# A streaming encoder layer on 8 cores: where the first norm's factor is multiplied in, and in which order the projection starts

## The chip, the cores and the metric

One Trainium2 chip; the program runs on eight of its cores. There are no exchanges between cores. The metric is device microseconds of the slowest core.

## What is computed

One encoder layer for a prompt of 2048 tokens and for 32 new tokens of a running stream (the "tail"). Only the first part matters here:

```
h = x * rsqrt(mean(x^2) + eps) * norm1_g            # 1024 channels
z = h @ w_in                                         # one combined projection
fq, fk, fv, fl, gq, gk, gv, gg, gr = split(z)        # 512 512 512 8 256 256 512 16 512 columns
logf = log_sigmoid(fl + b_forget)                    # and its running sum
glog = log_sigmoid(gg @ w_gate2 + b_gate2) / 16      # and its running sum in pieces of 128
```

Forgetting attention (8 heads), gated linear attention (4 heads), the output projection, a SwiGLU and two more norms follow. Products of the projection are made in three passes of fp32r parts: an operand is split in a rounded high part and the rest, and high·high, high·low and low·high are added.

## The kernel before, in words

build_program runs three stages one after the other: project, attend and merge_and_ffn. Each is a block in which every engine has its own written-out queue, with semaphores between them, and all engines meet at its end. The change is in project alone (line 179 on).

Every core projects all 2080 tokens to keys, values, gates and the like, and only its own 260 tokens to queries. Tokens come in blocks: block 0 is the tail (32 tokens), blocks 1 to 4 have 512 tokens, block 5 has the core's own 260. x comes transposed, channels on partitions, in 8 groups of 128; a block's x comes in two halves of 256 tokens. The list XS (line 101) has these pieces: piece 0 is the tail, 1 and 2 are block 1, 3 and 4 block 2, and so on to 9, the own block.

A unit is one bank of PSUM: 24 products (8 channel groups by 3 passes). A "turned" unit (k, f, gk, and in block 5 q, gq, gr) has weights of 128 output channels (f: 40) as the stationary operand and the block's tokens as columns. A "rows" unit (v, gv) has 128 tokens stationary and 512 output channels as columns. A full block has 15 units: four k, f, two gk, four v, four gv; the tail has nine. UNITS (line 121) is the order; unit u goes to bank u mod 6 (RING), so TensorE waits before unit u for the output of unit u − 6. Bank 6 takes the norm's total, bank 7 the gate's product.

The norm of piece i, in its order over the engines:
- ScalarE squares it (square, line 412).
- VectorE adds the 8 channel groups with one reduction (sum_squares, line 536).
- TensorE adds over partitions by a product with ones (total, line 648): the sum stands in all 128 partitions, tokens in columns.
- ScalarE takes the root (root, line 416); VectorE the reciprocal, and multiplies x by g and by it in eight instructions of 256 columns, in place (scale, line 543).
- ScalarE rounds that to the high part of h (high_h, line 423); GpSimd subtracts for the low part (low_h, line 383). x has two slots; x_square lies on the memory of h_high.

Weights: 15 slots of the first wave (0 to 3 k, 4 f, 5 and 6 gk, 7 to 10 v, 11 to 14 gv), ten later ones for the own tokens. ScalarE rounds each (high_w, line 427), GpSimd (even) or VectorE (odd) subtracts (subtract_w, line 291).

Where things stand is written out by unit number. Each queue runs a loop over u and does in step u what belongs there; ScalarE and VectorE handle the output of unit u − 1 in step u (out, lines 431 and 556). ScalarE copies turned units from PSUM to a stage tile of four places and for keys first to k_parts; VectorE copies rows units and subtracts for the low part of keys. SP stores in step u what unit u − 2 left. Block b's x is loaded at load_at(b), the first unit of the block before; the norm of its half h follows at norm_at:

```
    return load_at(b) + 2 + 3 * h if b >= 2 else -1
SQUARE_AT = {norm_at(i): i for i in range(3, NXS)}
ROOT_AT = {norm_at(i) + 1: i for i in range(3, NXS)}
HIGH_AT = {norm_at(i) + 2: i for i in range(3, NXS)}
```

TensorE does total(i) right behind unit norm_at(i). The forget gate (fox_abs to fox_lo) follows unit f in steps 1 to 7, its values in zf, soft and cum (two buffers); the second gate (gate, gate_abs, gate_low, gate_soft, gate_sum) has its product behind units F + 2 and F + 4. Pieces 0, 1 and 2, weights 0 to 6 and the small inputs are handled ahead of the loop, in an order of their own on each queue; all of ScalarE, VectorE and TensorE wait there for c_in, the four small inputs.

## Time and profile before

| | |
|---|---|
| median of 3 runs | 1126.41 us (1120.55 to 1191.62) |
| the profiled execution's own time | 1125.54 us |
| its span on the slowest core (7) | 1124.0 us (other cores 1106.4 to 1123.3) |
| TensorE busy in that span | 936.1 us, 83% |
| VectorE, ScalarE, GpSimd busy | 498.2, 355.0, 244.0 us |
| first product of a unit | 38.46 us |
| last product of project | 469.38 us |

The span runs from the first to the last instruction of a core, and the time includes what lies around it (1.5 us here). Times in the rows are microseconds from the span's start.

### The profile page before, as it was taken

The numbers are of one execution on the slowest core, as the hardware profiler recorded it, in microseconds if no ns is written. First come the engines' busy times: TensorE is split into PE (matmuls) and PEld (weight loads), VectorE is DVE, ScalarE is ACT, GpSimd is POOL, SyncE is SP. The second block draws the span as 40 slices with busy tenths as digits, with TensorE's granted clock in tenths as the row PEclk, the third lists the DMA queues.
The fourth block names the chain that finished last, engine by engine and source line by source line (L and its number), as shares of the span: only waits on it lengthen the run. The fifth ranks groups of instructions, "written<-read, shape, count | busy, mean of one in ns | idle before, by whom it ended". The sixth has DMA issues, their size and how long they took to land. (4 is left out here: it accounts for less than half of the span.)

```text
span 1124.0 us, 16095 instructions; the slowest of 8 cores (1106.4 to 1124.0 us)
## 1 busy us (share of the span) xinstructions
PE 936.1 (83%) x5528; PEld 774.4 (69%) x5528; DVE 498.2 (44%) x798; ACT 355.0 (32%) x580; POOL 244.0 (22%) x117
## 2 busy tenths in 40 slices
PE   0699998999999999704589788988893879999995
PEld 0697686677678678701257576766673869999995
DVE  2831563542640371025665435344412457777422
ACT  2522221401421431120333434233311544444431
POOL 2440021200110120133222122222000414444440
PEclk9999999999999999955686689676665889999998
DMA  9113314213213524198963545620004626556611
GB/s 291 59 31 95 118 58 150 66 68 140 85 68 104 178 76 142 46 224 194 254 176 111 122 102 143 215 48 20 20 1 133 252 83 195 174 183 225 210 54 39
DMA packets 60975, 139.18 MB, mean 124 GB/s; under 512 B 10304, under 2 KB 29520, under 8 KB 55984
## 3 DMA queue, kind: packets, MB, share of 16 engines
q1 hardware_dynamic: 58432, 127.48, 38.0%
q10 hardware_dynamic: 2464, 10.66, 3.0%
q8 instruction: 47, 0.77, 0.3%
q14 instruction: 32, 0.26, 0.1%
HBM read 108.77 MB, written 29.35 MB: 123 GB/s over the span
## 5 line engine op out<-in xcount | busy, mean ns | idle before, releaser
L1860 PE MATMUL ps_ffn<-h,wsp_n 128*128 128x260 f32 x1056 | 130.3, 286 | 4.7 <-DVE h L1807 4.6
L1860 PEld LDWEIGHTS ps_ffn<-h,wsp_n 128*128 128x128 f32 x1056 | 129.6, 190 | 5.9 <-issue 5.8
L697 PE MATMUL ps_project<-h_high,w_high 128*128 128x512 f32 (+2 forms) x320 | 118.7, 371 | 2.0 <-POOL h_low L385 2.0
L1686 POOL TENSOR_TENSOR wsp_n<-wraw_n,wsp_n 128x1024 fp32r<-128x1024 f32 (+1 forms) x34 | 88.0, 2587 | 144.2 <-ACT wsp_n L1728 144.2
L697 PE MATMUL ps_project<-h_high,w_low 128*128 128x512 f32 (+2 forms) x320 | 117.2, 366 | 0.0
L697 PE MATMUL ps_project<-h_low,w_high 128*128 128x512 f32 (+2 forms) x320 | 116.8, 365 | 0.0
L1035 POOL TENSOR_TENSOR kx<-kx,kr 128x1024 f32<-128x1024 f32 (+1 forms) x27 | 61.5, 2283 | 223.9 <-ACT kx L1088 223.9
L697 PE MATMUL ps_project<-w_high,h_high 128*128 128x512 f32 (+1 forms) x272 | 107.1, 394 | 0.0
L385 POOL TENSOR_TENSOR h_low<-x_raw,h_high 128x2048 fp32r<-128x2048 f32 (+2 forms) x10 | 42.5, 4249 | 295.6 <-ACT h_high L425 295.6
L697 PE MATMUL ps_project<-w_low,h_high 128*128 128x512 f32 (+1 forms) x272 | 106.0, 390 | 0.0
L697 PE MATMUL ps_project<-w_high,h_low 128*128 128x512 f32 (+1 forms) x272 | 106.0, 390 | 0.0
L1728 ACT ACTIVATE wsp_n<-wraw_n 128x1024 fp32r<-128x1024 f32 (+1 forms) x68 | 76.9, 1133 | 52.5 <-PE ps_ffn L1860 52.3
L1435 PE MATMUL ps_attend<-ka,qa 128*128 128x512 f32 x48 | 29.7, 619 | 56.9 <-DVE qb L1170 34.3
L697 PEld LDWEIGHTS ps_project<-h_high,w_high 128*128 128x128 f32 x320 | 68.2, 213 | 10.9 <-issue 2.5
L697 PEld LDWEIGHTS ps_project<-h_low,w_high 128*128 128x128 f32 x320 | 68.4, 214 | 8.0
L697 PEld LDWEIGHTS ps_project<-h_high,w_low 128*128 128x128 f32 x320 | 68.0, 213 | 8.1
L1686 DVE TENSOR_TENSOR wsp_n<-wraw_n,wsp_n 128x1024 fp32r<-128x1024 f32 (+1 forms) x34 | 45.6, 1345 | 53.3 <-ACT wsp_n L1728 53.3
L1467 PE MATMUL ps_attend<-pt,va 128*64 128x256 f32 (+15 forms) x256 | 55.7, 362 | 15.9 <-DVE ot L1196 15.9
L1860 PE MATMUL ps_ffn<-a,wsp_n 128*128 128x260 f32 x528 | 65.7, 285 | 0.0
L1860 PEld LDWEIGHTS ps_ffn<-a,wsp_n 128*128 128x128 f32 x528 | 64.3, 188 | 0.4
L697 PEld LDWEIGHTS ps_project<-w_high,h_high 128*128 128x128 f32 (+1 forms) x272 | 49.8, 183 | 17.7 <-issue 6.1
L1789 DVE TENSOR_TENSOR a<-act_in,a 128x260 fp32r<-128x260 f32 x22 | 52.8, 2398 | 18.0 <-ACT a L1762 17.1
(196 smaller groups left out, 1537.7 us busy)
## 6 DMA issues: line engine op xcount, KB each, us to landing
w_raw<-in_w_in SPq DMA_DIRECT2D x24, 512.0 KB, 12.5
wraw_n<-in_w_gate SPq DMA_DIRECT2D x22, 512.0 KB, 3.5
wraw_n<-in_w_up SPq DMA_DIRECT2D x22, 512.0 KB, 5.0
wraw_n<-in_w_down SPq DMA_DIRECT2D x16, 704.0 KB, 4.7
x_raw<-in_x_all ACTq DMA_DIRECT2D x8, 1024.0 KB, 8.9
cache<-in_cache_k SPq DMA_DIRECT2D x8, 1024.0 KB, 13.5
cache<-in_cache_v SPq DMA_DIRECT2D x8, 1024.0 KB, 6.9
out_new_kT<-stage SPq DMA_DIRECT2D x16, 256.0 KB, 3.3
```

The source lines that it names most:

```text
L385: pool.tensor_tensor(xs_view(i, h_ring[LO]), xs_view(i, x_raw), xs_view(i, h_high).bitcast(F32), ALU.subtract).then_inc(h_lo, 1)
L697: last = pe.matmul(out, lhs, rhs, start=k == 0 and m == 0, stop=k == KD - 1 and m == 2)
L1035: pool.tensor_tensor(x, x, kr[:, b:b + 1, :, 0:n].to_broadcast([P, 2, 2, n]), ALU.mult).then_inc(kx_step, 1)
L1435: pe.matmul(out, qa[:, b, rows], ka[:, b, cols], start=True, stop=False)
L1467: last = pe.matmul(ps[0:HD, B_FO, first:OP], va[:, (h // 2) % 2, key, (h % 2) * HD:(h % 2 + 1) * HD], pt[:, m % 2, base + first:base + OP] ...
L1686: return e.tensor_tensor(wsp[:, t % SPLIT, LO, 0:k], wraw[:, t % RAW, 0:k], wsp[:, t % SPLIT, HI, 0:k].bitcast(F32), ALU.subtract)
L1728: act.activation(wsp[:, t % SPLIT, HI, 0:k], wraw[:, t % RAW, 0:k], ACT.Copy).then_inc(w_hi, 1)
L1789: dve.tensor_tensor(a2[:, LO, n], act_in[:, n % 2], a2[:, HI, n].bitcast(F32), ALU.subtract).then_inc(a_lo, 1)
L1860: last = pe.matmul(bank(t), wsp[:, t % SPLIT, w, k], rhs, start=i == 0 and k == 0 and m == 0, stop=(kind != "down" or i == 1) and k == dep ...
```

## The change

All of it is in project.
- high_h now rounds x·g in eight activations with g as a per-partition scale, straight from x; low_h moves to VectorE, as eight instructions x·g − high. The reciprocal root is kept as inv_row (tokens in columns, all partitions) and, new, inv_col (tokens on partitions). Turned units are multiplied by inv_row on VectorE when they leave PSUM, rows units by inv_col on ScalarE. Keys' high part is then made from the stage tile, not from PSUM, and their low part one step later.
- total makes inv_col's sums with one more product of one column for each tile of 128 tokens (not for the own block).
- The sum over 8 groups is three additions of halves; there is one x_square of 260 tokens, with memory of its own, and one ssum and rms.
- All weight splits are VectorE's; GpSimd only fills constants. Splits of weights 7 to 14 come two steps later.
- norm_at is two steps later, high_h and low_h stand with square, total one unit behind square's; the order of the first 16 units and of all that is ahead of the loop is new. g1 has its own semaphore and comes first, the other small inputs come behind the weights.
- cum has one buffer and a carry column, soft lies on kb_parts, and the gate's running sum is four scans of 128 columns where one scan used a row of resets (unreset).

The diff's core:

```diff
-UNITS = (turned_units(0) + turned_units(1) + rows_units(0) + rows_units(1)
+UNITS = (turned_units(0)[0:2] + turned_units(1, "k") + turned_units(0)[2:5] + turned_units(1, "gk") + turned_units(0, "gk")
+         + rows_units(0) + turned_units(1, "f") + rows_units(1)
          + [x for b in range(2, OWNB) for x in turned_units(b) + rows_units(b)]
          + [(kind, j, OWNB) for kind, j in SECOND_WAVE])
 NU = len(UNITS)
...
-    return load_at(b) + 2 + 3 * h if b >= 2 else -1
+    return load_at(b) + 4 + 3 * h if b >= 2 else -1
...
-HIGH_AT = {norm_at(i) + 2: i for i in range(3, NXS)}
+INVERT_AT = {norm_at(i) + 2: i for i in range(3, NXS)}
...
-W_AT = {i: 7 + i for i in range(NW1 - 7)}
+W_AT = {2 + i: 7 + i for i in range(NW1 - 7)}
...
-        with nc.sbuf_tensor("x_square", [P, 2, KD * BLK], F32) as x_square:
-            pass
+        x_square = sb("x_square", [P, KD * OWN])
...
+        def col_tiles(i):
+            b, h, n = XS[i]
+            return [] if b == OWNB else [(0, NEW)] if b == TAIL else [(0, P), (1, P)]
...
-            load_w(0)
-            sp.dma_start(g1[:], d["norm1_g"]).then_inc(c_in, 16)
+            sp.dma_start(g1[:], d["norm1_g"]).then_inc(g1_in, 16)
+            for s in range(NW1):
+                load_w(s)
             sp.dma_start(bg[:], d["b_gate2"]).then_inc(c_in, 16)
             sp.dma_start(bf[fox_rows], d["b_forget"]).then_inc(c_in, 16)
             sp.dma_start(wg2[:], d["w_gate2"]).then_inc(c_in, 16)
-            for s in range(1, NW1):
-                load_w(s)
...
-            def low_h(i):
-                pool.wait_ge(h_hi, i + 1)
-                pool.tensor_tensor(xs_view(i, h_ring[LO]), xs_view(i, x_raw), xs_view(i, h_high).bitcast(F32), ALU.subtract).then_inc(h_lo, 1)
-
...
-            subtract_w(pool, 6)
-            for u in range(NU):
-                if u in W_AT and W_AT[u] % 2 == 0:
-                    subtract_w(pool, W_AT[u])
-                if u in HIGH_AT:
-                    low_h(HIGH_AT[u])
...
-                act.activation(xs_view(i, x_square), xs_view(i, x_raw), ACT.Square).then_inc(squared, 1)
+                if i:
+                    act.wait_ge(summed, i)
+                act.activation(square_view(i), xs_view(i, x_raw), ACT.Square).then_inc(squared, 1)
+
+            def high_h(i):
+                slot_free(act, XS[i][0])
+                hi, x = xs_view(i, h_high), xs_view(i, x_raw)
+                for k in range(KD):
+                    last = act.activation(hi[:, k], x[:, k], ACT.Copy, scale=g1[:, k:k + 1])
+                last.then_inc(h_hi, 1)
...
-            def high_h(i):
-                act.wait_ge(scaled, i + 1)
-                act.activation(xs_view(i, h_high), xs_view(i, x_raw), ACT.Copy).then_inc(h_hi, 1)
+                if i:
+                    act.wait_ge(inverted, i)
+                last = act.activation(rms[:, 0:n], ps[:, B_NORM, 0:n], ACT.Sqrt, scale=1.0 / D, bias=eps[:])
+                if tiles:
+                    rows = tiles[0][1]
+                    last = act.activation(rms[0:rows, OWN:OWN + len(tiles)], ps[0:rows, B_NORM, OWN:OWN + len(tiles)], ACT.Sqrt,
+                                          scale=1.0 / D, bias=eps[0:rows])
+                last.then_inc(rooted, 1)
 
             def high_w(s):
...
+                    rows = shape_of(u)[0]
+                    act.wait_ge(unit_done, u + 1)
+                    act.wait_ge(inverted, last_xs(b) + 1)
                     wait_stage(act, u)
-                    dst = stage_of(u)
-                if UNITS[u] in KEYS:
+                    act.activation(stage_of(u), bank(u), ACT.Copy, scale=inv_col[0:rows, b % 2, j:j + 1]).then_inc(r_out, 1)
+                elif UNITS[u] in KEYS:
                     i = KEYS.index(UNITS[u])
+                    wait_out(act, u)
                     if i >= 2:
                         act.wait_ge(parts_stored[i % 2], 32 * (i // 2))
-                    act.activation(k_parts[:, i % 2, HI], bank(u), ACT.Copy).then_inc(key_hi, 1)
-                act.activation(dst, bank(u), ACT.Copy, scale=SCALE if kind == "q" else 1.0).then_inc(t_out, 1)
+                    act.activation(k_parts[:, i % 2, HI], stage_of(u), ACT.Copy).then_inc(key_hi, 1)
...
-            act.wait_ge(c_in, 64)
+            act.wait_ge(g1_in, 16)
             square(0)
+            high_h(0)
             high_w(0)
+            high_w(1)
+            square(1)
+            high_h(1)
             root(0)
-            high_w(1)
-            high_h(0)
-            square(1)
+            square(2)
+            high_h(2)
             high_w(2)
+            high_w(3)
             root(1)
-            square(2)
-            high_w(3)
-            high_h(1)
+            high_w(4)
             root(2)
-            high_w(4)
             high_w(5)
-            high_h(2)
             high_w(6)
+            act.wait_ge(c_in, 48)
             for u in range(NU):
                 if u in LOAD_X_AT:
                     load_x(LOAD_X_AT[u])
...
                     high_w(W_AT[u])
                 if u in SQUARE_AT:
                     square(SQUARE_AT[u])
...
+            def low_h(i):
+                dve.wait_ge(h_hi, i + 1)
+                lo, hi, x = xs_view(i, h_ring[LO]), xs_view(i, h_high).bitcast(F32), xs_view(i, x_raw)
+                for k in range(KD):
+                    last = dve.scalar_tensor_tensor(out=lo[:, k], in0=x[:, k], scalar=g1[:, k:k + 1], in1=hi[:, k],
+                                                    op0=ALU.mult, op1=ALU.subtract)
+                last.then_inc(h_lo, 1)
+
             def sum_squares(i):
...
-                dve.tensor_reduce(ssum[:, i % 2, 0:n], xs_view(i, x_square).rearrange("p k t -> p t k"), AX.X, ALU.add).then_inc(summed, 1)
-
-            def scale(i):
-                n = XS[i][2]
+                if i:
+                    dve.wait_ge(totaled, i)
+                x = square_view(i)
+                dve.tensor_tensor(x[:, 0:4], x[:, 0:4], x[:, 4:8], ALU.add).then_inc(halved, 1)
+                dve.wait_ge(halved, 2 * i + 1)
+                dve.tensor_tensor(x[:, 0:2], x[:, 0:2], x[:, 2:4], ALU.add).then_inc(halved, 1)
...
-                dve.reciprocal(inv[:, 0:n], rms[:, i % 2, 0:n]).then_inc(inverted, 1)
-                dve.wait_ge(inverted, i + 1)
-                x = xs_view(i, x_raw)
-                for k in range(KD):
-                    last = dve.scalar_tensor_tensor(out=x[:, k], in0=x[:, k], scalar=g1[:, k:k + 1], in1=inv[:, 0:n],
-                                                    op0=ALU.mult, op1=ALU.mult)
-                last.then_inc(scaled, 1)
+                if b >= 2:
+                    wait_out(dve, last_use(b - 2))
+                last = dve.reciprocal(inv_row[:, b % 2, HB * h:HB * h + n], rms[:, 0:n])
+                if tiles:
+                    rows = tiles[0][1]
+                    last = dve.reciprocal(inv_col[0:rows, b % 2, 2 * h:2 * h + len(tiles)], rms[0:rows, OWN:OWN + len(tiles)])
+                last.then_inc(inverted, 1)
...
+                dve.scalar_tensor_tensor(out=dst, in0=bank(u), scalar=SCALE if kind == "q" else 1.0, in1=inv_row[0:rows, b % 2, 0:n],
+                                         op0=ALU.mult, op1=ALU.mult).then_inc(t_out, 1)
...
-                dve.tensor_tensor_scan(pos[:, 0:n], unreset[:, 0:n], neg[:, 0:n], 0.0, ALU.mult, ALU.add).then_inc(g_sum, 1)
-
-            dve.wait_ge(c_in, 64)
+                for at in range(0, n, P):
+                    m = min(P, n)
+                    last = dve.tensor_tensor_scan(pos[:, at:at + m], ones[:, 0:1].to_broadcast([P, m]), neg[:, at:at + m], 0.0, ALU.mult, ALU.add)
+                last.then_inc(g_sum, 1)
+
+            dve.wait_ge(filled, 2)
+            dve.wait_ge(g1_in, 16)
+            low_h(0)
             sum_squares(0)
-            scale(0)
+            subtract_w(dve, 0)
             subtract_w(dve, 1)
+            invert(0)
+            low_h(1)
             sum_squares(1)
-            scale(1)
+            low_h(2)
+            subtract_w(dve, 2)
+            subtract_w(dve, 3)
+            invert(1)
             sum_squares(2)
-            subtract_w(dve, 3)
-            scale(2)
+            subtract_w(dve, 4)
+            invert(2)
             subtract_w(dve, 5)
+            subtract_w(dve, 6)
+            dve.wait_ge(c_in, 48)
             for u in range(NU):
-                if u in W_AT and W_AT[u] % 2:
+                if u:
+                    out(u - 1)
+                if u >= 2:
+                    low_keys(u - 2)
+                if u in W_AT:
                     subtract_w(dve, W_AT[u])
                 if u in SQUARE_AT:
+                    low_h(SQUARE_AT[u])
                     sum_squares(SQUARE_AT[u])
-                if u in ROOT_AT:
-                    scale(ROOT_AT[u])
-                if u:
-                    out(u - 1)
...
-                pe.matmul(ps[:, B_NORM, 0:n], ones[:], ssum[:, i % 2, 0:n], start=True, stop=True).then_inc(totaled, 1)
-
-            def wait_w(s):
-                pe.wait_ge(w_lo[s % 2], s // 2 + 1)
+                last = pe.matmul(ps[:, B_NORM, 0:n], ones[:], ssum[:, 0:n], start=True, stop=True)
+                for t, rows in tiles:
+                    last = pe.matmul(ps[0:rows, B_NORM, OWN + t:OWN + t + 1], ssum[:, P * t:P * t + rows], ones[:, 0:1], start=True, stop=True)
+                last.then_inc(totaled, 1)
...
-            for i in range(3):
-                total(i)
             for u in range(NU):
+                if u == F_AT[0]:
+                    pe.wait_ge(c_in, 48)
                 unit(u)
-                if u in SQUARE_AT:
-                    total(SQUARE_AT[u])
+                if u in (0, 3, 4):
+                    total({0: 0, 3: 1, 4: 2}[u])
+                if u - 1 in SQUARE_AT:
+                    total(SQUARE_AT[u - 1])
                 if u in GATE_AT:
                     gate(*GATE_AT[u])
```

## Rows read from the trace of the kernel before

**Rows 1.** The page: busy time by engine, and the granted clock in 40 slices

```profile
PE 936.1 (83%) x5528; PEld 774.4 (69%) x5528; DVE 498.2 (44%) x798; ACT 355.0 (32%) x580; POOL 244.0 (22%) x117
...
PEclk9999999999999999955686689676665889999998
```

**Rows 2.** Stretches: length, busy time by engine, PEclk, DMA share, GB/s

```profile
0.00:38.40 38.40, 2.36 (x6) 1.51 (x7) 17.40 (x23) 12.17 (x12) 9.03 (x12) 1.00 0.79 254
38.40:71.10 32.70, 32.70 (x171) 32.57 (x169) 21.45 (x15) 14.47 (x22) 21.83 (x7) 1.00 0.02 4
71.10:172.20 101.10, 99.19 (x421) 73.86 (x420) 38.76 (x54) 24.87 (x36) 11.57 (x3) 1.00 0.27 84
172.20:440.90 268.70, 259.76 (x1103) 202.55 (x1104) 108.60 (x119) 72.09 (x90) 31.07 (x8) 0.99 0.33 110
```

**Rows 3.** TensorE's waits until 440 us, then those of the first 60 us

```profile
PE ps_project L653 <- DVE ssum L541: 44.9, 8, 16.8
...
  PE ps_project L653: 36.0, 3
```

**Rows 4.** The opening in the order of time: start, length, engine, line

```profile
15.90 1.04 ACT L429 ACTIVATE w_high<-w_raw 128x1024 fp32r<-128x1024 f32 x1
...
20.55 1.21 DVE L293 TENSOR_TENSOR w_low<-w_raw,w_high 128x1024 fp32r<-128x1024 f32 x1
...
21.04 1.89 ACT L414 ACTIVATE x_square<-x_raw 128x2048 f32<-128x2048 f32 x1
...
30.74 3.25 DVE L552 SCALAR_TENSOR_TENSOR x_raw<-x_raw,g,inv 128x256 f32<-128x256 f32 x8
...
50.77 10.39 DVE L293 TENSOR_TENSOR w_low<-w_raw,w_high 128x1024 fp32r<-128x1024 f32 x3 [2.87 <-ACT w_high L429]
```

**Rows 5.** Loads of x: issue, and time from issue to landing

```profile
L410 ACTq DMA_DIRECT2D x_raw<-in_x_all x2: 443/447/451, 1.5 to 2.0; - x2
...
DMA to landing us min/median/max: 4.5/6.6/8.6
```

**Rows 6.** One total of the loop: ScalarE, VectorE, TensorE in turn

```profile
185.25 0.60 ACT L448 ACTIVATE k_parts<-ps_project 128x512 fp32r<-128x512 f32 x1 [4.35 <-PE ps_project L697]
...
186.22 1.92 ACT L414 ACTIVATE x_square<-x_raw 128x2048 f32<-128x2048 f32 x1
...
188.31 3.73 DVE L541 TENSOR_REDUCE ssum<-x_square 128x256 f32<-128x2048 f32 x1 [6.55 <-ACT x_square L414]
...
192.29 0.67 PE L653 MATMUL ps_project<-ssum,ones 128*128 128x256 f32 x2 [1.82 <-DVE ssum L541]
192.63 0.56 PE L697 MATMUL ps_project<-h_high,w_high 128*128 128x512 f32 x1
```

**Rows 7.** A gate: its product, then gate_abs on ScalarE

```profile
216.90 1.12 PE L706 MATMUL ps_project<-zf,wg 16*128 16x512 f32 x2
...
219.10 0.69 ACT L478 ACTIVATE pos<-ps_project,bg 128x512 f32<-128x512 f32 x1 [4.23 <-DVE neg L603]
```

**Rows 8.** Groups by shape until 470 us; last, eight copies elsewhere

```profile
L485 ACT ACTIVATE pos<-pos,ones 128x512 f32<-128x512 f32 x8 | 5.8, 724 | 0.7
...
L483 ACT ACTIVATE pos<-pos 128x512 f32<-128x512 f32 x8 | 5.0, 629 | 0.5 <-ACT pos L478 0.3
...
L421 ACT ACTIVATE rms<-ps_project,eps 128x256 f32<-128x256 f32 x8 | 3.8, 474 | 17.6 <-PE ps_project L653 17.6
...
L552 DVE SCALAR_TENSOR_TENSOR x_raw<-x_raw,g,inv 128x256 f32<-128x256 f32 x64 | 26.0, 478 | 0.8
...
L548 DVE RECIPROCAL inv<-rms 128x256 f32<-128x256 f32 x8 | 14.0, 1751 | 15.3 <-ACT rms L421 15.3
...
L566 DVE TENSOR_TENSOR k_parts<-stage,k_parts 128x512 fp32r<-128x512 f32 x16 | 10.9, 688 | 37.0 <-ACT stage L449 37.0
...
871.69 2.57 ACT L1744 ACTIVATE m<-mraw 128x260 fp32r<-128x260 f32 x8
```

**Rows 9.** TensorE around its hole at 172 us

```profile
172.26 0.47 PE L697 MATMUL ps_project<-h_high,w_high 128*128 128x512 f32 x1 [1.97 <-POOL h_low L385]
...
174.12 0.63 PE L697 MATMUL ps_project<-h_low,w_high 128*128 128x512 f32 x1
174.54 0.63 PE L697 MATMUL ps_project<-h_high,w_low 128*128 128x512 f32 x1
...
188.73 0.39 PE L697 MATMUL ps_project<-h_high,w_low 128*128 128x512 f32 x1
188.96 0.39 PE L697 MATMUL ps_project<-h_high,w_high 128*128 128x512 f32 x1
```

## What the change does to the time: a prediction

> **What bounds the kernel now.** I read the page first, for the engine that is busy most and for its clock [rows 1]: TensorE is busy 83% of the span, no other engine over 44%. The stretches of the span come next [rows 2]. The change touches only the first stage, which ends at about 470 us, so the rest (654 us) should only move along. In that stage the reader is to see two things: until 38.4 us TensorE does almost nothing (2.36 us), and from there on it is full but for short holes. So the stage's time is the start of packed matmuls, plus their work, plus the holes. In the list of TensorE's waits [rows 3] nearly all holes belong to one thing, the matmul that totals the squares (line 653) and waits for VectorE's sum: 44.9 us, of which 36.0 in the opening (three waits) and 8.9 in the loop (five waits); a sixth hole of 1.97 us waits for GpSimd's low half of h [rows 9]. So the loop has 10.9 us of holes. I then followed the opening and one loop step in the order of time [rows 4 to 7].
>
> **The opening.** Now all of the norm's chain stands ahead of the first product. In the new order a product needs only x·g, split; so tail units k0 and k1 come first, then the four key units of block 1. I lay the queues out with durations of rows.
> Landing: x's two halves are issued at 1.5 and 2.0 us and land at most 8.6 us later, about 8 and 10.6 us [rows 5]. The second weight now shares the engines with them; 2.2 MB of x and two weights of 0.5 MB, at the mean 254 GB/s of the opening [rows 2], end at about 13 us. I take 12.7; it could be 10.6 (x's own landing) or 14.3, when ScalarE started in this run.
> ScalarE: split of weight 1 (1.05) from 12.7, square of x half 0 (1.89, starts 1.85 apart) [rows 4], eight pieces of h_high, root. How long a piece is no row shows: the nearest is eight 260-column copies, 2.57 us together, with no pointer operand [rows 8]. A pointer as bias made an activation of the same shape 0.72 and not 0.63 us [rows 8]. I take 0.32 + 0.09 = 0.41 a piece, 3.3 us for eight (bounds 2.57 and, at the 0.47 us of the root's row without overlap, 3.8). One copy of 2048 columns takes 1.91 now, so that edit costs 1.4 us each time. The Trainium skill, page ScalarE: Activation LUTs, section What ACT_TABLE_LOAD costs, puts a fixed 186 ns on each activation and about 93 ns on each pointer operand, with 93 ns of overlap between neighbours; that speaks against cutting one operation in eight, and would make the eight 3.2 us, the sum 0.2 us or less better per chain. This trace's pointer rows (0.72 beside 0.63) agree on the pointer.
> So: 12.7, 13.7, 15.5, h_high half 0 at 18.8, root 0 at 19.1; VectorE inverts by 19.75, low half of h in eight pieces 3.25 (the eight scaling pieces of now have that shape [rows 4]) to 23.0, sum of squares to 25.5. The sum is now three additions of 1024, 512 and 256 columns: 1.21, 0.69 and 0.42 plus two short waits, 2.55 for the reduction's 3.73 [rows 4, 6, 8] (the 0.42 is my estimate from the first two). Square 2 has to wait for it, as there is one x_square: to 27.5, h_high to 30.8, low half to 34.2. The first full unit can start at 34.4. Tail units k0 and k1 run from about 12.5 to 23, in idle time.
> Gains: 38.4 − 34.4 = 4.0, and two tail units that are no longer in the packed part. All seven tail units take 32.7 us now [rows 2]: six of 128 rows of weights and the narrow f; 5.1 each. Two are 10.2 us.
> Losses here: totals 1 and 2 move into the packed part, 0.34 each with a pause (0.9 for both). Behind unit 3 there is a ring: total 1, root 1, invert 1 (1.75 [rows 8]), sum 2, total 2. It takes 6.75 us, unit 4 covers 6.3: 0.45. Then weights 4, 5, 6 and invert 2 stand ahead of VectorE's first output, and unit 6 needs the bank of unit 0: 0.4. Together 0.8 us (0 to 3). All weight splits on VectorE cost nothing: alone one takes 1.21 us [rows 4], while three beside GpSimd's work took 10.39; from unit 5 to unit 13 VectorE has 16 us of work and TensorE over 40 us to do.
>
> **Edits that I cost at nothing.** Small loads: g goes first on SP's queue, where weight 0 now stands, so that load starts 0.4 us later and is not needed before 8 us; bg, bf and w_gate2 move behind all fifteen weights, whose loads are done by 38.4 us (no data moves from there to 71, [rows 2]), and ScalarE and VectorE wait for them at about 57 us, TensorE at unit 8, about 68. Without that cover each microsecond of lateness would count. The splits of the row weights come two steps later, and unit 13, which needs the first of them, comes at about 95 us. x for block 2 is asked for one unit earlier. The output of a turned unit now waits for its block's factor: in the loop that is made at step 9 of the block before, 27 us ahead. What it would hold is VectorE's queue and with it the bank ring; six banks are 27 us of product time. The forget gate's single cum with a carry column, soft laid on kb_parts (its wait is for a store made half a block before), and four scans of 128 in place of one with a reset row (1.5 us for 1.2) lie on VectorE beside products, with nothing of TensorE's behind them for five units. The last outputs move from ScalarE to VectorE at the same size: the stage's end keeps its length. Bound for all of these: 0 to 1.5 us of loss; no gain, since none is waited for now.
>
> **The loop.** Removed: scaling x (3.25 us twice a block) and the waits of h on it. Added: low h on VectorE, outputs by either factor (one instruction for one, 0.7 us for 0.6), column totals. VectorE has some 32 us of work for each block's 82 us of TensorE, so no engine becomes full. What counts is again the chain to the total. Now: unit end T, ScalarE's two key copies, square from T+1.35, reduction, total at T+7.4, after one unit (5.45): 1.8 us of hole ([rows 6], where T is some 0.35 ahead of k_parts, 184.9). After: the total stands two units behind (10.9 us), but the chain has grown: VectorE's output to T+1.15, ScalarE's high key copy, square T+1.8 to 3.65, h_high to 7.05, low h to 10.4, sum to 12.95, total at T+13.2. Hole 2.3 us, three times (blocks 3, 4 and the own one). At the other place square waits behind gate_abs, which starts 2.3 us after T ([rows 7], where T is just ahead of the gate's product, 216.8): total at T+14.35, TensorE ready at T+12.05 (one gate more): 2.3, twice. In block 1 ScalarE copies rows and has no keys: 1.5 and 0.45. Sum 13.4 for 10.9 of now (with the 1.97, whose cover is now: low h at T+9.6, needed at T+10.9). Loss 2.5 (bounds: gain 10.9 when it fits; loss 13 when pieces don't overlap).
> Column totals: 8 halves of 2 tiles, each an f32 product of one column with its own 128-wide weights. No row shows one. The pair of passes of the row total delays the next product by 0.34 [rows 6]; a column has less data and as much weight load: 0.25 a tile, 0.5 a half, 4.0 in all (1.7 to 5.4, at 0.11 and 0.34 a tile).
> **The clock.** The tail units start a matmul each 0.21 us, and the first full unit after them still at 0.43, as in [rows 9], before it falls to 0.227: they never ran at the 2.4 GHz level, though the granted clock reads 1.00 there. After, five tail units follow full ones, in two groups, so each group starts fast. In [rows 9] a hole began at 170.3 and the slow spacing was there by 174.1, under 3.8 us later; I take 3.3 us at double pace, a gain of 3.3 for each group, and two more slow restarts of full units of 2.0 us (ten matmuls 0.2 us late each). +2.6 in all; bounds −4.0 (slow from the first) and +11.0 (fast all through, no restarts).
> **Sum**: 4.0 + 10.2 − 0.9 − 0.8 − 2.5 − 4.0 + 2.6 = 8.6 us. The profiled execution took 1125.5 us (span 1124.0), 0.9 under the median of the three runs (1126.4), so it stands for them. 1125.5 − 8.6 = 1117.
>
> **Rivals.** *Tail units keep the fast clock* (0.20): 11.0 instead of 2.6, so 1108.5. For it: a product for them is issued without any hole. Against: 33 us of them did not raise the clock [rows 2].
> *The holes of the loop go* (0.10): if the chain is 2.3 us shorter (faster pieces, early x), 13.4 back: 1104. For: twice the distance. Against: five steps in a row, each with its row.
> *The opening does not move* (0.10), the change not doing what it says: weight 1 or g lands late, or a wait I take as met holds ScalarE four us; full units from 38.4, 1121.
> *The chain outgrows its two units* (0.13), the other side: h_high 3.8, low h 3.8 (0.478 each, as the scaling pieces last [rows 8]), the additions no faster than the reduction's 3.75: 2.3 more in each of seven places, 16 us, and holes of over 4 us drop the clock in five more places than the two of now (2.0 each): 26, so 1143. It decides from 1.2 us more per hole, where the gain of 8.6 is gone. Against: each overlap is in the rows.
>
> **The numbers.** My forecast has 0.47. 2% (22.5 us) is about what a measurement of this kernel can tell: under 1103.9 is faster, over 1148.9 slower. Half of the second rival, some of the first and a little of mine are below: 0.13. A third of the last is above: 0.04. The range takes in the first and third rival whole, and half of the last: 1103 to 1132. Alone, mine has 1112 to 1123.
>
> **What would show it.** Unit 2 (a 512-column product) at 34 us; two tail units by 23 us; 0.41 us per piece of h_high; sums of 2.55; seven waits for the sum in the loop, five of them 2.3 us; the stage's last matmul 8.6 us earlier; 0.21 us spacing of tail units a few us into each group; the rest of the span as long as now. Wrong if the holes are gone, or the tail's matmuls stay at 0.11, or if other stages change.

## The result, and the profile after

The changed kernel takes 1137.85 us (median of 18 runs, 1127.5 to 1151.1), the kernel before on the same chips 1124.24 us. The ratio is 1.0079, with a 95% interval of [1.0048, 1.0110]: 0.8% slower, where 0.8% faster was forecast, and outside the range of 1103 to 1132. The ratio leaves out runs in which one die is over 1% longer than the other at a lower clock or which are over 1.5% above the fastest, and since the stretch told of below lowers a core's clock too, that drops six of the eighteen here, so the two medians, 1.2% apart, are the better measure. The profiled execution took 1130.3 us with a span of 1128.7, so it lies 7.6 us under the median.

The page, answering [rows 1]. The mean granted clock stands in tenths of full speed:

```profile
PE 948.7 (84%) x5545; PEld 785.3 (70%) x5562; DVE 476.1 (42%) x879; ACT 380.0 (34%) x654; POOL 166.5 (15%) x92
...
PEclk9988988888889999965668788778665889999998
```

TensorE is busy for 12.6 us longer, and its clock row reads 8 in ten of the eleven slices between 56 and 367 us, where [rows 1] has 9 all along. Where in the stage that falls differs by core. These are stretches of core 6 (the slowest) and of core 4: length, TensorE's busy time and matmuls, PEclk, DMA share, GB/s.

```profile
core 6: us, PE busy (x), PEclk, DMA share, GB/s
60.00:100.00 40.00, 40.00 (x217) 0.83 0.32 98
100.00:160.00 60.00, 57.13 (x242) 0.99 0.19 72
160.00:180.00 20.00, 20.00 (x73) 0.76 0.53 176
180.00:326.00 146.00, 145.54 (x546) 0.81 0.27 78
```

```profile
core 4: us, PE busy (x), PEclk, DMA share, GB/s
60.00:100.00 40.00, 40.00 (x218) 0.83 0.30 96
100.00:160.00 60.00, 57.38 (x243) 1.00 0.20 73
160.00:180.00 20.00, 19.76 (x81) 0.91 0.49 186
180.00:326.00 146.00, 139.68 (x595) 1.00 0.24 87
```

The reader is to see two things. Both cores drop between 60 and 100 us, where the two groups of tail units stand (from 62 and 83 us). And from about 170 us core 6 (core 7 too) runs 146 us and more at a granted clock of 0.81, neither of the clock's two levels, with 546 matmuls where core 4 makes 595. That never happens in the trace of before. The stage's last product starts at 462.9 to 474.3 us on the six cores without such a stretch (mean 468.8) and at 481.1 and 479.2 us on the two that have it; before, at 465.7 to 470.7 (mean 468.4). The forecast had 459.8. So the six gained nothing, and the two lost 11.3 us more.

TensorE's waits on core 0 until 440 us, answering [rows 3]:

```profile
PE ps_project L734 <- DVE w_low L306: 13.5, 1, 13.5
PE ps_project L734 <- DVE h_low L539: 12.2, 1, 12.2
PE ps_project L692 <- DVE ssum L553: 11.9, 6, 2.9
```

The opening on core 6, in the order of time, answering [rows 4]:

```profile
10.21 1.06 ACT L431 ACTIVATE w_high<-w_raw 128x1024 fp32r<-128x1024 f32 x1 [3.26 <-DMA w_raw<-in_w_in]
...
12.85 0.36 PE L734 MATMUL ps_project<-h_high,w_high 128*128 128x32 f32 x1 [12.85 <-DVE w_low L306]
...
15.53 1.06 ACT L431 ACTIVATE w_high<-w_raw 128x1024 fp32r<-128x1024 f32 x1 [4.26 <-DMA w_raw<-in_w_in]
...
18.29 3.28 ACT L414 ACTIVATE h_high<-x_raw,g 128x256 fp32r<-128x256 f32 x8
...
23.62 0.37 PE L734 MATMUL ps_project<-h_high,w_low 128*128 128x32 f32 x1
...
25.44 1.22 DVE L549 TENSOR_TENSOR x_square<-x_square 128x1024 f32<-128x1024 f32 x1
26.76 0.69 DVE L551 TENSOR_TENSOR x_square<-x_square 128x512 f32<-128x512 f32 x1
27.55 0.42 DVE L553 TENSOR_TENSOR ssum<-x_square 128x256 f32<-128x256 f32 x1
...
33.27 3.25 DVE L539 SCALAR_TENSOR_TENSOR h_low<-x_raw,g,h_high 128x256 fp32r<-128x256 f32 x8 [5.29 <-ACT h_high L414]
...
36.67 0.77 PE L734 MATMUL ps_project<-h_high,w_high 128*128 128x512 f32 x1 [12.68 <-DVE h_low L539]
```

Every length is as forecast (eight pieces 3.28 for 3.3, the three additions 2.53 for 2.55), and tail units k0 and k1 run from 12.85 to 24.0 us, in idle time. One arrival is not: weight 1 is there at 15.5 us for 12.7, so the first product of 512 columns starts at 36.7 and not 34.4 (at 36.3 on the mean of the six cores).

One total of the loop on core 0, answering [rows 6] and [rows 9]:

```profile
151.79 1.91 ACT L408 ACTIVATE x_square<-x_raw 128x2048 f32<-128x2048 f32 x1
...
153.60 3.29 ACT L414 ACTIVATE h_high<-x_raw,g 128x256 fp32r<-128x256 f32 x8
...
156.99 3.26 DVE L539 SCALAR_TENSOR_TENSOR h_low<-x_raw,g,h_high 128x256 fp32r<-128x256 f32 x8 [3.04 <-ACT h_high L414]
...
160.16 1.22 DVE L549 TENSOR_TENSOR x_square<-x_square 128x1024 f32<-128x1024 f32 x1
...
162.97 1.19 PE L692 MATMUL ps_project<-ssum,ones 128*128 128x256 f32 x2 [2.87 <-DVE ssum L553]
163.95 0.85 PE L694 MATMUL ps_project<-ones,ssum 128*128 128x1 f32 x4
...
165.24 0.63 PE L734 MATMUL ps_project<-h_low,w_high 128*128 128x512 f32 x1
165.66 0.63 PE L734 MATMUL ps_project<-h_high,w_low 128*128 128x512 f32 x1
```

The squares are ready at 153.7, but VectorE's sum starts at 160.16. Its queue holds the low parts of h first, and those wait for the high ones. The hole is 2.87 us, and behind it products start 0.43 us apart, at the 1.2 GHz level.

### The profile page after: what moved, and what is told of

It is laid out like the page before. It is cut to its first block and busy times, and to the rows that moved or that the text cites. A ratio compares the mean times of both kernels' runs of the same rounds, so it can differ in the third digit from the quotient of the medians.

```text
span 1128.7 us, 16358 instructions; the slowest of 8 cores (1100.5 to 1128.7 us)
## 1 busy us (share of the span) xinstructions
PE 948.7 (84%) x5545; PEld 785.3 (70%) x5562; DVE 476.1 (42%) x879; ACT 380.0 (34%) x654; POOL 166.5 (15%) x92
## 5 line engine op out<-in xcount | busy, mean ns | idle before, releaser
L734 PE MATMUL ps_project<-h_low,w_high 128*128 128x512 f32 (+2 forms) x320 | 119.2, 373 | 0.0
L734 PE MATMUL ps_project<-w_high,h_high 128*128 128x512 f32 (+1 forms) x272 | 113.0, 416 | 0.0
L734 PE MATMUL ps_project<-w_low,h_high 128*128 128x512 f32 (+1 forms) x272 | 112.1, 412 | 0.0
L734 PE MATMUL ps_project<-w_high,h_low 128*128 128x512 f32 (+1 forms) x272 | 112.0, 412 | 0.0
L582 DVE SCALAR_TENSOR_TENSOR stage<-ps_project,inv_row 128x512 f32<-128x512 f32 (+2 forms) x40 | 21.8, 547 | 133.3 <-PE ps_project L734 133.2
L734 PEld LDWEIGHTS ps_project<-w_high,h_high 128*128 128x128 f32 (+1 forms) x272 | 53.1, 195 | 20.2 <-issue 7.5
```

The costliest lines, as they stand in the source:

```text
L582: dve.scalar_tensor_tensor(out=dst, in0=bank(u), scalar=SCALE if kind == "q" else 1.0, in1=inv_row[0:rows, b % 2, 0:n], op0=ALU.mult, op1= ...
L734: last = pe.matmul(out, lhs, rhs, start=k == 0 and m == 0, stop=k == KD - 1 and m == 2)
```

## The experiments

Four theories came out of the two traces. D: the loop's holes, with the clock's falls behind them, cost much more than their length. C: a stretch at a granted clock of 0.81 sets the slowest core. A: the products themselves are spaced wider. R: the new order of the first units gives what was forecast, or its groups of narrow products take it back. e1 to e4 ran on one chip, e5 to e8, e9 to e12 and e13 to e16 each on another. The kernel before ran beside every group, the changed kernel beside none.

**e1: h's place in SBUF, in the kernel before.**

```
+        shift = sb("shift", [P, 32])
         with nc.sbuf_tensor("x_square", [P, 2, KD * BLK], F32) as x_square:
```

> The kernel before with one unused tensor of 128 bytes a partition ahead of h_high, so that h_high and h_low start at an odd multiple of 128 bytes, as they do after the change, and nothing else. Theory A (the place of h in SBUF costs the products their pace): full products start each 0.2325 us and not each 0.227, over some 1440 of them, so the project stage ends 7 to 9 us later and the time is 0.6 to 0.8% up. Rival B (the pace comes from something else of the change, such as what VectorE and ScalarE do beside): no difference, within 0.3%, spacing as before.

1131.44 us beside 1127.23, ratio 1.0021 [0.9985, 1.0057]: the time alone is unclear. The trace is not. It shows 20 us of packed products of e1, and of e2, both on core 0:

```profile
240.00:260.00 20.00, 20.00 (x88) 1.00 0.11 42
```

```profile
240.00:260.00 20.00, 20.00 (x90) 1.00 0.11 40
```

The kernel before has 90 in these 20 us, the changed one 88. 128 B in front of h widen the spacing on core 0 from 0.2276 to 0.2323 us on the mean (most are 0.226 or 0.227 without them, 0.228 to 0.241 with them) and end the stage at 474.1 (mean of the cores), 5.7 later. The buffers behind h move too, but a unit's products read only h and the weights, and the weights stay. The change does this through its new x_square of 8320 B, which is 128 more than a multiple of 512.

**e2: the same place given back to the changed kernel.**

```
-        x_square = sb("x_square", [P, KD * OWN])
+        x_square = sb("x_square", [P, KD * OWN + 96])
```

> The changed kernel with x_square 384 bytes longer, so that h_high and h_low start at a multiple of 512 bytes, as before the change. Theory A: spacing of full products back to 0.227, 7 to 9 us less than the changed kernel, so close to the kernel before or a little under it (ratio 0.995 to 1.002). Rival B: as the changed kernel, 1.008. Theory C (a granted clock of 0.81 over 150 us on a pair of cores makes the slowest core) says that the slowest core keeps such a stretch and stays 1.005 to 1.01 whatever the spacing does.

1137.12, ratio 1.0093 [1.0052, 1.0133]. The spacing is back, the time is not: six of the eight cores now show the stretch at 0.81 (143 to 163 us long). The loop waits longer, too, 15.7 us on core 0 for the changed kernel's 11.9:

```profile
PE ps_project L692 <- DVE ssum L553: 15.7, 6, 5.2
```

Most of that is the last hole, 5.2 us for 2.8. There ScalarE's square stands behind a copy of keys, and the copy waits until a store of the key part before it has landed. In the changed kernel and in e2, on core 0:

```profile
379.03 0.63 ACT L446 ACTIVATE k_parts<-stage 128x512 fp32r<-128x512 f32 x1 [4.95 <-DMA scratch_k_lo<-k_parts]
```

```profile
375.78 0.63 ACT L446 ACTIVATE k_parts<-stage 128x512 fp32r<-128x512 f32 x1 [5.91 <-DMA scratch_k_lo<-k_parts]
```

e2's two cores without a stretch end at 469.6 and 464.8 (mean 467.2, for 468.8). So with the holes left in the place of h gains little, and what sets the slowest core is the stretch.

**e3: the loop's totals one unit later.** Block 2's norm starts one unit earlier.

```
-    return load_at(b) + 4 + 3 * h if b >= 2 else -1
+    return load_at(b) + (3 if b == 2 else 4) + 3 * h if b >= 2 else -1
...
-ROOT_AT = {norm_at(i) + 1: i for i in range(3, NXS)}
-INVERT_AT = {norm_at(i) + 2: i for i in range(3, NXS)}
+ROOT_AT = {norm_at(i) + 2: i for i in range(3, NXS)}
+INVERT_AT = {norm_at(i) + 3: i for i in range(3, NXS)}
...
-                if u - 1 in SQUARE_AT:
-                    total(SQUARE_AT[u - 1])
+                if u - 2 in SQUARE_AT:
+                    total(SQUARE_AT[u - 2])
```

> The changed kernel with the total of squares two units behind the square's unit and not one, root and reciprocal one step later, and the norm of block 2 one step earlier. Theory D (the loop's holes and the falls of the clock that follow them are the loss): the seven holes of 1.5 to 3 us go, 12 us, and with them most slow restarts behind them, 4 to 8 us: 1.5% below the changed kernel, ratio to before 0.992 to 0.996. Theory A alone: the holes go but the spacing of 0.2325 stays. If holes are worth nothing the ratio stays 1.008.

1114.99 us is the median of ten runs, 1.1% under the kernel before; the ratio 0.9837 [0.9803, 0.9871] is that of the faster five alone. The ten fall in two halves, and each run's clocks tell them apart: in the faster five (1104.0 to 1110.3) the lowest mean clock of a core is 0.865 to 0.869, in the others (1119.7 to 1127.6) 0.835 to 0.850. The profiled one (1126.0) is of the second kind. Here are its cores 4 and 6:

```profile
core 4: us, PE busy (x), PEclk, DMA share, GB/s
60.00:100.00 40.00, 40.00 (x211) 0.79 0.31 96
100.00:260.00 160.00, 160.00 (x605) 0.81 0.22 81
```

```profile
core 6: us, PE busy (x), PEclk, DMA share, GB/s
60.00:100.00 40.00, 40.00 (x218) 0.83 0.30 98
100.00:260.00 160.00, 159.25 (x681) 1.00 0.27 100
```

The last product starts at 450.7 us (mean) on the six cores without the stretch, at 469.3 and 469.9 on the two with it: it costs some 19 us of the stage. The holes' removal moves the others from 468.8 to 450.7.

**e4: five tail units in one group.** The second group grows from three units to five, the third shrinks to the two of rows.

```
-UNITS = (turned_units(0)[0:2] + turned_units(1, "k") + turned_units(0)[2:5] + turned_units(1, "gk") + turned_units(0, "gk")
+UNITS = (turned_units(0)[0:2] + turned_units(1, "k") + turned_units(0)[2:7] + turned_units(1, "gk")
```

> The changed kernel with the five tail units behind the four keys of block 1 in one group (k2, k3, f, gk0, gk1), so that the clock falls once there and not twice. By my prediction a group gains 3.3 us at double pace and costs a restart of 2.0, so one group less loses 1.3 us. Rival: the measured restarts cost more than the fast part gives, and one group is 1 to 4 us better than two. Both are near what three rounds can tell; the windows of TensorE from 36 to 110 us of the profile decide.

1137.1, ratio 1.0043 [0.9995, 1.0092]. By its time it can't be told from the changed kernel; six cores have the stretch in the profile, and two of its ten runs (1124.4 and 1125.9 us) have no core under 0.864. The trace speaks against one group: the two cores without a stretch end at 476.5 and 472.4, 5.6 behind the changed kernel's six, and only 46 to 72 of the tail's products are under 0.15 us apart, for 81 to 117.

**e5: e3 with e2's place of h.**

> The changed kernel with its totals one unit later, as in the run that took 1115, and h's rings moved 384 B so that they begin at a multiple of 512 B again. Theory A (the products' spacing of 0.2333 us is a loss of its own): spacing back to 0.2267 for some 1240 of 1470 products, 5 to 6 us of the projection, so 1100 to 1109 where no core has a stretch at a granted clock of 0.81. Theory C (products packed more closely bring on more stretches at 0.81): such stretches on more cores than without the move, and a median no better, 1115 to 1128.

1102.42 (six runs, 1098.7 to 1104.2), ratio 0.9796 [0.9763, 0.9828]. The last product starts at 446.0 (mean), 4.7 before that of e3's six cores without the stretch, and no core of the profile has one. Closer packing alone did not bring it on in these six runs.

**e6: e3 with the tail's units put between full ones one by one.** Block 2's norm starts one unit earlier still, in e7 too.

```
+T0, T1, R1 = turned_units(0), turned_units(1), rows_units(1)
+UNITS = (T0[0:2] + T1[0:2] + [T0[2], T1[2], T0[3], T1[3], T0[4], T1[5], T0[5], T1[6], T0[6], R1[0]]
+         + rows_units(0) + [T1[4]] + R1[1:]
```

> The changed kernel with its totals one unit later and the tail block's units put between the first block's one by one from the fourth unit on (one pair at the end), in place of groups of three and four. Theory D (a stretch of narrow or no products drops the granted clock, and each way back costs): neither fall at 65 and 87 us, 4 to 10 us less in the projection than with the groups. Theory C (a stretch at 0.81 begins where several cores come back from the half clock together): with no way back left in the first 200 us no core has such a stretch, every run at 1098 to 1110. If the stretches do not hang on the way back: half of the runs at 1120 to 1127 as before.

1109.05, ratio 0.9848 [0.9803, 0.9892], no stretch in the profile, but no gain either: the clock falls four times before 100 us instead of twice, and the stage ends some 2 us later than with groups.

**e7: e3 with the old order of units.**

```
+UNITS = (turned_units(0) + turned_units(1) + rows_units(0) + rows_units(1)
```

> The changed kernel with its totals one unit later, but the tail block's seven turned units all first and its two units of rows behind the first block's turned ones, as in the kernel before. Theory R (the new order of the first units is worth its two hidden units, and a little more): 8 to 12 us slower than the run with groups that has no stretch at 0.81, 1114 to 1122, projection ending at 458 to 464 us. Rival (the order costs what it hides, by the falls of the clock after each group): the same time as with groups, 1104 to 1112, with no fall of the clock at 65 and 87 us and no stretch at 0.81.

1124.08, ratio 0.9987 [0.9965, 1.0010]. The last product starts at 466.9 (mean), 16.2 behind e3's cores without the stretch. The clock falls on no core before the stage's end, and no core has a stretch. Its waits on core 0 say what the old order costs with all weight splits on VectorE. Of the 31.0 us, 26.9 are the waits of the opening; the third wait is 4.0, at 63.4 us:

```profile
PE ps_project L733 <- DVE w_low L305: 31.0, 3, 13.7
PE ps_project L733 <- DVE wf_low L305: 5.8, 1, 5.8
```

So 9.8 of the 16.2 us (4.0 and 5.8) are waits among the tail's units for splits, which neither e3 nor the kernel before has. And k0 and k1 run ahead of the opening here as well, from 13.3 to 24.4 us. The run therefore does not price the two hidden units. It says that the old order of units does not fit the order in which VectorE now makes the splits.

**e8: the totals one unit later in the kernel before.**

```
-    return load_at(b) + 2 + 3 * h if b >= 2 else -1
+    return load_at(b) + (1 if b == 2 else 2) + 3 * h if b >= 2 else -1
...
-ROOT_AT = {norm_at(i) + 1: i for i in range(3, NXS)}
-HIGH_AT = {norm_at(i) + 2: i for i in range(3, NXS)}
+ROOT_AT = {norm_at(i) + 2: i for i in range(3, NXS)}
+HIGH_AT = {norm_at(i) + 3: i for i in range(3, NXS)}
...
-                if u in SQUARE_AT:
-                    total(SQUARE_AT[u])
+                if u - 1 in SQUARE_AT:
+                    total(SQUARE_AT[u - 1])
```

> The kernel before with its loop's totals one unit behind their place (roots, scalings and splits one unit later too; the second block's chain begins one unit earlier). Theory D (the holes cost what they show, with the clock's falls): the loop's holes of 10.9 us go, and 2 to 4 us of slow restarts with them: 11 to 15 us faster than before, 1110 to 1116. Rival (the chain of the kernel before has no room: scaling and splitting end later and the next block's first unit waits): 1122 to 1135. If the first holds, the later totals are a gain of their own that either kernel can have, and of the 18 us between the changed kernel with late totals and the kernel before only some 5 belong to the change.

1111.18, ratio 0.9885 [0.9844, 0.9926]; the stage ends at 457.2 (mean), 11.2 earlier. Later totals are a gain of their own, in the kernel before too. With them in both kernels, and h in its old place, the change is worth 1111.2 − 1102.4 = 8.8 us.

**e9: only VectorE's order in the loop.**

```
                 if u in SQUARE_AT:
-                    low_h(SQUARE_AT[u])
                     sum_squares(SQUARE_AT[u])
+                    low_h(SQUARE_AT[u])
```

> The changed kernel as it stands, but in the loop VectorE adds up the squares ahead of h's low parts (the totals keep their place). Theory D (the loop's holes of 2.9 us come from the low parts, 3.3 us, and the high ones, 3.3 us, that stand ahead of the sums): the waits for ssum in the loop go, the projection ends at 449 to 455 us where no core has a stretch at 0.81, and the time is that of the run with later totals, 1104 to 1112 (or 1120 to 1127 where such a stretch comes). Rival (the sums are late for another reason, such as the evictions ahead of them): holes of over 1 us stay and the time is 1120 or more.

1104.72, ratio 0.9809 [0.9758, 0.9860]. Two swapped lines give 33 us (1137.9 to 1104.7, in separate sets of runs), of which 18.8 are the end of the stage on cores without a stretch. VectorE and TensorE on core 0, around the total that had the hole shown above:

```profile
150.50 0.42 DVE L553 TENSOR_TENSOR ssum<-x_square 128x256 f32<-128x256 f32 x1
151.50 3.26 DVE L539 SCALAR_TENSOR_TENSOR h_low<-x_raw,g,h_high 128x256 fp32r<-128x256 f32 x8 [0.57 <-ACT h_high L414]
```

```profile
156.31 0.59 PE L692 MATMUL ps_project<-ssum,ones 128*128 128x256 f32 x2
156.74 0.50 PE L694 MATMUL ps_project<-ones,ssum 128*128 128x1 f32 x4
```

The sum is there 5.4 us ahead of its product. The stage ends at 450.0 (mean), on all eight cores without a stretch.

**e10: e9 with e2's place of h.**

> As the run before it, with h's rings at a multiple of 512 B. Theories A and D together: another 5 us less, 1098 to 1105, and no stretch at 0.81. If close packing brings on such stretches after all: 1115 to 1125 in half of the runs.

1102.66, ratio 0.9792 [0.9746, 0.9838]. The stage ends at 442.8 (mean), 7.2 before e9's; of that the slowest core's span keeps less, as its later stages vary by core. Beside e5 it is the fastest of the kernels in full, 2% faster than the kernel before.

**e11: e5 without the column products.** The factor of each row is left out, and the row units leave PSUM unscaled.

```
-            return [] if b == OWNB else [(0, NEW)] if b == TAIL else [(0, P), (1, P)]
+            return []
```

> The changed kernel with later totals and aligned h, without the column products: the two products of one column behind each total, their root and their inverse go, and the row units leave PSUM unscaled (the factor of each row is left out). The prediction priced the column products at 4.0 us in all; the traces show some 0.4 us behind each of the nine totals, so 3 to 4 us: 1098 to 1100 against 1102.4. Rival (they cost more than they show, by queueing weight loads behind them): 1092 to 1096. Other rival (they are hidden): 1102.

1099.43, ratio 0.9765 [0.9715, 0.9814]; the stage ends 4.0 us before e5's (442.0 for 446.0), just what the forecast has. Some of it may be the clock: behind 100 us it falls on seven of e5's cores and on two of e11's. One of its four runs (1132.6 us, not in the ratio) has the cores of one die at 0.823 to 0.842.

**e12: longer holes in the kernel before.**

```
                 dve.wait_ge(squared, i + 1)
+                if i >= 3:
+                    dve.memset(spare[:], 0.0)
```

> The kernel before with a memset of 896 elements (some 0.8 us by the row of 2048 in 1.77 us) put ahead of each of the loop's sums of squares, so that its holes are 2.6 to 2.9 us long, as in the changed kernel. Theory C' (long holes make the granted clock fall, and a fall with its way back brings on stretches at 0.81): the slow restarts double, stretches at 0.81 come on some cores, 1135 to 1150. Theory D alone (a hole costs itself and its slow restart): 6 holes by 0.8 us and 3 to 6 us of restarts, 1132 to 1138, no stretch at 0.81. Rival (stretches at 0.81 belong to the new order of the first units or to the faster products): the same 1132 to 1138.

1133.15, ratio 1.0075 [1.0051, 1.0099]; the stage ends 6.8 us later (475.2), and no core of the profile has a stretch. TensorE's waits for the sums grow by 3.5 us on core 0 (44.3 to 47.8). The clock falls three or four times on each core before the stage's end, for none to two times, so about half of the loss is put down to slower restarts. Long holes alone did not bring on the stretch here; one of ten runs (1141.1 us) lists one core at 0.857.

What does was the open question of the last four. **e13** keeps only the hole of block 2 (one of the six, 2.9 us), **e14** takes only that away, **e15** is the changed kernel with the old order of units, **e16** has e6's order and all holes. e15 and e16 also start block 2's norm one unit earlier.

```
-                    low_h(SQUARE_AT[u])
-                    sum_squares(SQUARE_AT[u])
+                    i = SQUARE_AT[u]
+                    for step in (sum_squares, low_h) if XS[i][0] > 2 else (low_h, sum_squares):
+                        step(i)
```

(e13; e14 has == 2 there.)

> The changed kernel with the sums ahead of the low parts in every block of the loop but block 2, so that only the two holes at about 156 and 173 us stay. If block 2's hole brings on the stretch at a granted clock of 0.81 that starts near 170 us: cores with that stretch in nearly all runs, 1118 to 1130. If the later holes do, or all of them together: no stretch, and 1104 plus two holes with their restarts, 1109 to 1113.

> The changed kernel with the sums ahead of the low parts in block 2 alone, so that the hole at 156 us goes and those of the later blocks stay. If block 2's hole brings on the stretch: none at 170 us, and 1104 plus four holes with their restarts, 1112 to 1122. If the stretch comes from the tail groups or from the later holes: as the changed kernel, 1127 to 1145.

> The changed kernel, holes and all, with the tail block's units first as in the kernel before. If the stretch at 0.81 needs the new order of the first units (its falls of the clock at 65 and 87 us): no stretch, and 1124 plus the holes' 15, 1136 to 1142. If the hole at 156 us is enough: stretches on some cores, 1145 to 1160.

> The changed kernel, holes and all, with the tail block's units put one by one between the first block's. If the stretch needs only a hole at about the right time behind a long dense run: as the changed kernel, 1127 to 1145 with stretches. If it needs the long falls at 65 and 87 us: none, and 1109 plus the holes' 15, 1120 to 1126.

| run | us | ratio | stretch at 0.81 |
|---|---|---|---|
| e13 | 1114.31 | 0.9891 [0.9834, 0.9949] | none in the profile; clocks 0.851 and 0.846 on cores 6 and 7 in one of four runs (1121.7 us) |
| e14 | 1119.96 | 0.9945 [0.9919, 0.9971] | none, no core under 0.863 in ten runs |
| e15 | 1140.54 | 1.0122 [1.0080, 1.0165] | none, no core under 0.872 in four runs |
| e16 | 1129.38 | 1.0011 [0.9975, 1.0047] | none in the profile; one of nine runs at 0.838 (1137.2 us), two more, not in the ratio, at 0.811 and 0.768 (1158.2 and 1185.9 us) |

The changed kernel shows a core under 0.86 in all of its 18 runs. Without block 2's hole (e14), without the long groups of narrow products (e16), or with the later holes alone gone (e13), that is rare or gone. That it takes them together to make it regular fits these runs but is not shown, as the chip may have a share: e2, e3 and e4, which have the stretch in their profiles, all ran on the first chip, the changed kernel was not run beside any of the others, and the chips of its own 18 runs are not on record. It needs no hole: in e3 it came in half of the runs, from 101 us on, right behind the second tail group.

## Why the prediction was wrong

**The opening** was right in its lengths and 2.3 us short in its end (36.7 for 34.4); weight 1 landed 2.8 late. **The reorder**: the two tail units run in idle time, as forecast. What that gives (10.2) no run prices alone. **The totals by column** cost the 4.0 us forecast (e11).

**The loop** came near in how long it is waited for in all, 11.9 on core 0 for 13.4, but not hole by hole: six waits and not seven, two of 2.8 us and four of 1.5 to 1.7, where five of 2.3 were forecast. The near total is in part luck: the same loop with h in its old place waits 15.7 (e2), and the last hole (1.8 to 3.9 on the six cores) hangs on a store that is in no term. It was wrong in two other ways. Its chain was laid out correctly, with the low parts ahead of the sum, and the text still took that order for given and asked only what it costs; e9 shows that it costs the stage 18.8 us, far more than its 11.9. The five later holes, 8.7 us long together, are 13.1 of that (e13 ends at 455.7, mean). And the term stopped at the hole's length.

**The clock** is the step that failed. It counted two more slow restarts. Counted over the spacings in the trace, the changed kernel has 52 to 82 full products more than 0.3 us apart on the six cores without a stretch (mean 68), before 22 to 38 (mean 34): 34 more, 0.2 us each, 6.9 us for the 4.0 forecast. Its other half, that each tail group runs fast at first, held and gave a little more (81 to 117 of the tail's 168 products under 0.15 us apart, for 24 before). A stretch at 0.81 was in no row of before and in no rival. It is 11.3 us of the stage on its two cores here and some 19 in e3. Without it the sum below would be 1126, inside the range. The Trainium skill, page TensorE: Matmul & The Clock Gate, under Seeing it yourself, tells of a peak-current limiter that puts a whole die at 13/16 of the clock (1.95 GHz) once three of its cores run dense matmuls. The level agrees (0.8125, and a spacing of 0.2625 us for 0.227 or 0.232); the condition does not. All eight cores of the kernel before are dense for 400 us without it, here it holds two cores of a die (6 and 7; 4 and 5 in e3) and not the others, and ends after some 160 us with the load unchanged. In each trace that has it, its long part starts within 6 us of the moment at which cores of the die come back from the 1.2 GHz level, nearly together (core 7 here is taken along with core 6). That coming back together is what trips it is argued, not shown, and it can't be enough: the four cores of the other die come back at 165 to 169 us in the same execution, and all eight of e5, e9 and e10 between 91 and 98 us, without a stretch. Why e3 has it in half of its runs and e5, e9 and e10 in none of theirs stays open; they ran on other chips.

**The spacing** of the products is a term that the forecast put at nothing without a reason. It is 5.7 us of the stage in e1, 4.7 from e3 to e5 and 7.2 from e9 to e10, where there are few or no holes to take it back.

In sum, of the 9.0 us that the six cores are late against the forecast (468.8 for 459.8), 1.9 are the opening (36.3 for 34.4, mean), 5.7 the spacing by e1 and 2.9 the restarts; the holes (−1.8, 11.6 on the mean for 13.4) and the tail's fast products (−1.4, 8.0 for 6.6) came out a little better, which leaves 1.7 without a place. The stretch adds 11.3. 1117 + 9.0 + 11.3 = 1137.3 lies beside the measured 1137.85, but that is luck: the terms are read from the profiled execution, and that took 1130.3. There the stretch held one pair, where 14 of the 17 other runs have four or more cores under 0.86. And the rest of the span, forecast as unchanged, took 643.7 us there for 648.0 before (means of the cores), for which no run gives a cause.

**The rivals.** *The chain outgrows its two units* named the right place and direction, but by longer pieces, which are not there; its second half, that holes drop the clock, is what happened. *The holes of the loop go* is what e9 and e5 make of it: 1104 was forecast for that case, and 1104.7 and 1102.4 are measured. *Tail units keep the fast clock* was half right. *The opening does not move* did not happen.

## What to carry to other kernels

Look at each in-order queue for what stands ahead of the step on which the busiest engine waits. Here the sum needed only the squares, and stood behind 6.5 us of work (3.3 on each of two engines) that no product wanted for some units yet. Price a hole with its slow restart. On a program of all cores read the granted clock of every core in every run, since a level between the two usual ones can set the slowest core. And keep the addresses of a matmul's operands when a buffer in front of them is resized.

## What the hardware showed that was not expected

- The place in SBUF of h, which moves in turned units and is stationary in rows units, sets how closely fp32r products follow each other: 0.2276 us on the mean with h at a multiple of 512 B behind the first weight tile, 0.2323 with 128 B more (before and e1, core 0; e2 and e5 agree). Other distances were not tried.
- A granted clock of 0.8125 on pairs of cores for 143 to 163 us, beginning at 93 us at the earliest (e2, behind a first piece of 6 to 8 us from 79) and over by 337 (e4). With two lines swapped on VectorE none of four runs shows it (lowest mean clock of a core 0.866); whether that is the order of the work or the chip is not told apart.
- Breaking the narrow products up (e6) made the clock fall more often, not less: four times before 100 us for two.
